# State-space groups: the high parts one head later, the sums of decays inside a unit, the masked sums behind it

## The chip, the cores and the metric

One core of a Trainium2 chip runs the whole program in one launch. The metric is the device time of a run in microseconds. Three runs of the kernel before took 2855.94, 2866.23 and 2868.21 us, median 2866.23. A further execution was recorded by the profiler, and all rows below come from it.

TensorE appears as PE, VectorE as DVE, ScalarE as ACT, GpSimd as POOL and SyncE as SP. Each works off its own instruction list in order, and the lists meet only in semaphores: an instruction waits until a counter has reached a number, and counts another one up when it is done.

## What is computed

The reference has two blocks of two layers each on 512 positions of width 1024: first two layers of convolution and retention, then, with 16 positions put in front (528), a state-space layer, a latent attention layer and two MLPs. The change touches the state-space layer only. Its core, for 8 groups of 4 heads, reads

```python
cb = einsum('bclgn,bcsgn->bcgls', c_c, b_c)
decay = exp(where(causal, a_cs[..., :, None] - a_cs[..., None, :], -inf))
y_diag = einsum('bcgjls,bcsgjp->bclgjp', cb * decay, xdt)
y_off = einsum('bclgn,bcgjpn->bclgjp', c_c, prev) * exp(a_cs)
y = y_diag + y_off + xs * d_skip
g = y * silu(z)
g = g * rsqrt(mean(g * g over the 256 channels of a group) + EPS)
out = (g * norm_g) @ w_out
```

where z, xs, b_in, c_in and dt are columns of h @ w_in, all but z and dt after a convolution of four taps and a silu; a_cs are running sums of dt * a inside a chunk, and prev are the states that earlier chunks leave behind.

## The kernel before

**Weights.** All weight matrices are cut into units of 1024 x 128. Matmuls take two-part numbers: each factor is split into a high part (rounded by ACT) and a low part (the rest, subtracted by DVE or POOL), and a product is three matmuls, high by high, low by high, high by low (`pe_unit`, line 357). A unit is 48 matmuls of 264 columns: 8 row tiles, 3 products, 2 halves of the 528 positions. For each unit SP loads 512 KB into one of two buffers, ACT writes the high parts (`act_split`, line 1070), and POOL the low parts (`pool_low`, line 337: a subtraction of two tiles in SBUF). ACT splits three units ahead of PE.

**The groups.** `pe_ssd`, `act_ssd` and `dve_ssd` are the lists of the three engines, written out by hand; nothing plans them. While the heads of group g are worked off, the input projections of group g+1 fill PE: unit 0 to 3 of the next group (B, C and the two halves of x) stand one in each head, units 4 and 5 (z) in the setup between groups. In the last group, parts of the output projection (`pe_ssd_out`) stand where the units were.

**One head on PE**, h = 0 to 3, in this order: the unit (or output unit); in head 0, the sum of squares of the last group (`pe_ssd_total`); the *sums* of head h+1 (`pe_ssd_a`, line 613: two bf16 matmuls that put the running sums of decays of head h+1 into PSUM, on all rows); the *Y* of head h (`pe_ssd_y`, lines 644 and 647: 22 small matmuls); the *masks* of head h+1 (`pe_ssd_mask`, lines 624 and 626: four bf16 matmuls that write the same sums once more, with -1e30 above the diagonal). The masks wait until ACT has read the sums (`decay1`), since they overwrite them. The Y of head 2 waits for the first skip of the group (line 637), for heads 2 and 3 use the PSUM bank of heads 0 and 1 again.

**One head on ACT** (`act_ssd_decays`): the exponential of the sums, sb_cdec (line 1239); after the masks, six exponentials for sb_part (line 1242); then a weight split. In head 1 there follow the inverse root of the last group's mean (`act_rsqrt`) and that group's *high parts* (`act_ssd_high`, line 1251, two instructions, each behind the normed y that DVE writes).

**One head on DVE**: the *weights* of head h (`dve_ssd_weights`, lines 1901 and 1904: sb_cdec times C, sb_part times C.B); in head 2 the *skip* (`dve_ssd_skip`, line 1912: y out of PSUM, plus d times x); the *lift* of the unit just finished (`dve_ssd_lift`, line 1816: out of PSUM, times the norm's scale); in head 0 the mean of the last group; in head 1 its Newton step and *normed* y (`dve_ssd_normed`, lines 1497 to 1501 and 1936), and its *low parts* (`dve_ssd_low`, line 1944, each behind ACT's high part); then the *convolution* of the unit (`dve_ssd_conv`, lines 1838 to 1847). The lift waits for the whole unit. The skip waits for the Y of heads 0 and 1, and for the low parts of the group before (`mix2`), which read the tile that it writes.

Of the kernel before, what the change touches and what calls it, by code (L numbers as in the profile page):

```python
# [86 lines left out]
def rs_group(g):  # L87
    return 22 + g
# [37 lines left out]
HG = 4  # L126
# [30 lines left out]
def halves(t):  # L157
    return t.rearrange("p (a c) -> p a c", a=2)
# [341 lines left out]
def pe_dt(g, e):  # L500

    pe_units_behind_norm(g, e, 2, (U_DT, U_SSD), (4, 0), True)
# [23 lines left out]
def pe_ssd_unit(g, e, grp, i, blocks=range(KT)):  # L526

    S = g.S
    u = U_SSD + GROUP * grp + i
    bank = (0, 2, 0, 2, 0, 0)[i]  # L530
    if blocks[0] == 0:
        if i == 0 and grp:
            e.wait_ge(S["z_in"], 2 * grp)
        if i == 1 and grp:
            e.wait_ge(S["state"], STEPS_OF_STATE * grp)
        if i == 1 and grp >= 2:
            e.wait_ge(S["mean"], rs_group(grp - 2))
        if 2 <= i < 5:
            e.wait_ge(S["lifted"], 4 * grp + i - 1)
        if i == 5:  # L540
            e.wait_ge(S["z_in"], 2 * grp + 1)
        e.wait_ge(S["w_lo"], u + 1)
    mm = pe_unit(g, e, u, bank, (g.h_hi, g.h_lo), plan=[(k, k, bank, k == 0, k == 7) for k in blocks])
    if blocks[-1] == KT - 1:
        mm.then_inc(S["unit"], 1)
# [58 lines left out]
def pe_ssd_a(g, e, grp, h):  # L604

    S = g.S
    n = HG * grp + h
    if h == 0:
        e.wait_ge(S["bt2"], grp + 1)
    else:  # L610
        e.wait_ge(S["decay2"], n)
    for half in range(2):
        mm = e.matmul(g.flat(6 * 512 + 248 + HALF * half, HALF), g.sel[0:96, n:n + 1].to_broadcast([96, P]),
                      g.rows[0:96, HALF * half:HALF * half + HALF], start=True, stop=True)
    mm.then_inc(S["a_row"], 1)


def pe_ssd_mask(g, e, grp, h):

    S = g.S  # L620
    n = HG * grp + h
    e.wait_ge(S["decay1"], n + 1)
    for half in range(2):
        e.matmul(g.flat(6 * 512 + 248 + HALF * half, HALF)[0:Q], g.sel[0:96, n:n + 1].to_broadcast([96, Q]),
                 g.rows[0:96, HALF * half:HALF * half + HALF], start=True, stop=False)
        mm = e.matmul(g.flat(6 * 512 + 248 + HALF * half, HALF)[0:Q], g.ident16[0:Q, 0:Q],
                      g.mask_t[0:Q, 0:Q].unsqueeze(1).to_broadcast([Q, NC // 2, Q]), start=False,
                      stop=True)
    mm.then_inc(S["masked"], 1)
# [61 lines left out]
def pe_ssd_out(g, e, m, half, tiles=range(KT)):  # L691

    S = g.S
    u, bank = U_SSD_OUT + OUT_UNITS.index((m, half)), OUT_BANKS[m]
    if tiles[0] == 0:
        e.wait_ge(S["w_lo"], u + 1)
        if half == 0:
            if m == 0:
                e.wait_ge(S["z_in"], 2 * GROUPS)
            elif m == 1:  # L700
                e.wait_ge(S["mean"], rs_group(GROUPS - 2))
            elif m == 2:
                e.wait_ge(S["skip"], 2 * GROUPS)
            elif m == 3:
                e.wait_ge(S["mean"], rs_group(GROUPS - 1))
            else:
                e.wait_ge(S["add"], ADD_SSD + (m - 3 if m < 7 else 6))
    for k in tiles:
        e.wait_ge(S["mix2"], KT * half + k + 1)
        mm = pe_unit(g, e, u, bank, (g.mix_hi, g.mix_lo),  # L710
                     plan=[(k, KT * half + k, bank, half == 0 and k == 0, half == 1 and k == KT - 1)])
    return mm


def pe_ssd(g, e):
    S = g.S
    pe_dt(g, e)
    for i in range(1, 4):
        pe_ssd_unit(g, e, 0, i)
    pe_dt_turn(g, e)  # L720
    pe_ssd_setup(g, e, 0)
    for grp in range(GROUPS):
        last = grp == GROUPS - 1
        for h in range(HG):
            if not last:
                pe_ssd_unit(g, e, grp + 1, h)
            elif h < 2:
                pe_ssd_out(g, e, h, 0).then_inc(S["unit"], 1)
            else:
                pe_ssd_out(g, e, h - 2, 1, range(6))  # L730
            if h == 0 and grp:
                e.wait_ge(S["state"], STEPS_OF_STATE * (grp + 1))
                pe_ssd_total(g, e, grp - 1, 2)
            if h < HG - 1:
                pe_ssd_a(g, e, grp, h + 1)
            pe_ssd_y(g, e, grp, h)
            if h < HG - 1:
                pe_ssd_mask(g, e, grp, h + 1)
        if not last:
            pe_ssd_setup(g, e, grp + 1)  # L740
    pe_ssd_out(g, e, 2, 0)
    e.wait_ge(S["decay2"], HG * GROUPS)
    pe_ssd_total(g, e, GROUPS - 1, 6)
    pe_ssd_out(g, e, 3, 0)
    pe_ssd_out(g, e, 0, 1, range(6, 8)).then_inc(S["unit"], 1)
    pe_ssd_out(g, e, 1, 1, range(6, 8)).then_inc(S["unit"], 3)
    pe_ssd_out(g, e, 2, 1).then_inc(S["unit"], 1)
    pe_ssd_out(g, e, 3, 1).then_inc(S["unit"], 1)
    for m, half in OUT_UNITS[8:]:
        pe_ssd_out(g, e, m, half).then_inc(S["unit"], 1)  # L750
# [322 lines left out]
def act_rsqrt(g, e, n, mean, rinv):  # L1073

    S = g.S
    e.wait_ge(S["mean"], n)
    e.activation(rinv, mean, ACT.Ln).then_inc(S["mean_ln"], 1)
    e.wait_ge(S["mean_ln"], n)
    e.activation(rinv, rinv, ACT.Exp, scale=-0.5).then_inc(S["rinv0"], 1)
# [174 lines left out]
def act_ssd(g, e):  # L1254
    S = g.S
    act_dt(g, e)
    for i in range(1, 4):
        act_split(g, e, U_SSD + i + LEAD)
    act_ssd_silus(g, e, 0)
    act_dt_end(g, e)  # L1260
    act_ssd_setup(g, e, 0)
    for grp in range(GROUPS):
        e.preload_act_table_set("natural_log_exp_and_others")
        for h in range(HG):
            act_ssd_decays(g, e, grp, h)
            if grp < GROUPS - 1 or h < HG - 1:
                act_split(g, e, U_SSD + GROUP * (grp + 1) + h + LEAD)
            if h == 1 and grp:
                act_rsqrt(g, e, rs_group(grp - 1), g.mean[:, 0:L], g.rinv[:, 0:L])
                act_ssd_high(g, e, grp - 1)  # L1270
        act_ssd_silus(g, e, grp + 1)
        if grp < GROUPS - 1:
            act_ssd_setup(g, e, grp + 1)
    act_ssd_squares(g, e, GROUPS - 1)
    e.preload_act_table_set("natural_log_exp_and_others")
    act_rsqrt(g, e, rs_group(GROUPS - 1), g.mean[:, 0:L], g.rinv[:, 0:L])
    act_ssd_high(g, e, GROUPS - 1)
    for u in range(U_SSD_OUT + 6, U_SSD_OUT + 10):
        act_split(g, e, u)
    act_add(g, e, ADD_SSD, 0, 3)  # L1280
    act_add(g, e, ADD_SSD, 1, 3)
    for m in range(2, KT):
        first = U_SSD_OUT + (8 + m if m < 4 else 2 * m + 4)
        for u in range(first, min(first + (1 if m < 4 else 2), U_MLP0 + LEAD)):
            act_split(g, e, u)
        act_add(g, e, ADD_SSD, m, 3)
# [676 lines left out]
def dve_ssd(g, e):  # L1963
    S = g.S
    e.wait_ge(S["unit"], U_DT + 1)
    e.tensor_tensor(halves(g.cbd[:, :]), g.both(4), halves(g.scale[:, :]),
                    ALU.mult).then_inc(S["dt_scaled"], 1)
    dve_ssd_lift(g, e, 0, 0)
    dve_dt(g, e)
    dve_ssd_lift(g, e, 0, 1)  # L1970
    dve_ssd_conv(g, e, 0, 0)
    dve_ssd_lift(g, e, 0, 2)
    dve_dt_rows(g, e)
    dve_ssd_conv(g, e, 0, 1)
    dve_ssd_lift(g, e, 0, 3)
    dve_ssd_conv(g, e, 0, 2)
    dve_dt_tokens(g, e)
    dve_ssd_conv(g, e, 0, 3)
    dve_ssd_setup(g, e, 0)
    for grp in range(GROUPS):  # L1980
        last = grp == GROUPS - 1
        for h in range(HG):
            dve_ssd_weights(g, e, grp, h)
            if h == 2:
                dve_ssd_skip(g, e, grp, 0)
            if not last:
                dve_ssd_lift(g, e, grp + 1, h)
            if grp:
                if h == 0:
                    dve_ssd_mean(g, e, grp - 1, 2)  # L1990
                if h == 1:
                    dve_ssd_normed(g, e, grp - 1)
                    dve_ssd_low(g, e, grp - 1)
            if not last:
                dve_ssd_conv(g, e, grp + 1, h)
        dve_ssd_skip(g, e, grp, 1)
        if not last:
            dve_ssd_setup(g, e, grp + 1)
    grp = GROUPS - 1
    dve_ssd_gated(g, e, grp, 0)  # L2000
    dve_ssd_gated(g, e, grp, 1)
    dve_ssd_mean(g, e, grp, 6)
    dve_ssd_normed(g, e, grp)
    dve_ssd_low(g, e, grp)
# [467 lines left out]
```

## Time and profile before

| | |
|---|---|
| median of three runs | 2866.23 us |
| profiled execution | 2863.25 us |
| its span, first to last instruction | 2861.4 us |
| mean granted clock of TensorE | 0.949 |
| PE matmul busy | 2715.2 us, 95% |
| PE weight load busy | 2310.3 us, 81% |
| DVE busy | 1189.6 us, 42% |
| ACT busy | 976.4 us, 34% |
| POOL busy | 925.5 us, 32% |

A share of busy time is a mean over the whole span; the state-space groups are the stretch from 1138 to 1593 us, a sixth of it. The time lines give the start and length of each instruction, and in brackets how long its engine had been idle and what released it. PE's matmuls are pipelined, so their lengths overlap and starts are the safer thing to read. POOL's 377 subtractions of 128x1024 take 2457 ns on average.

### The profile page before, as it was taken

The page shows a single profiled execution, that of the slowest core. Times are in us where ns is not written, and L with a number is a line of the kernel's source. Part 1 is how long each engine was busy: PE and PEld are TensorE (multiplying, and loading weights), DVE is VectorE, ACT ScalarE, POOL GpSimd, SP SyncE. Part 2 cuts the span into 40 slices and gives each one's busy share as a digit, 9 for nine tenths or more (in the row PEclk, how much of TensorE's full clock was granted, in tenths as well). Part 3 has the DMA queues.
Part 4 walks back from the last instruction along what each step waited for, and adds up shares of the span by engine and source line. Part 5 has one row for each costly group of instructions (what it writes and reads, how often), then busy time and mean ns, then how long its engine had stood idle before and what let it go on. Part 6 is the DMA issues. An engine that isn't in the chain of part 4 may idle for free.

```text
span 2861.4 us, 35969 instructions
## 1 busy us (share of the span) xinstructions
PE 2715.2 (95%) x15144; PEld 2310.3 (81%) x15144; DVE 1189.6 (42%) x1641; ACT 976.4 (34%) x1479; POOL 925.5 (32%) x381
## 2 busy tenths in 40 slices
PE   6999999899999987999999999999979999999999
PEld 4777778677777777999888999999957777778887
DVE  6444441444444237666666331112344444421111
ACT  3333333323333333444334332223333333433222
POOL 3343344333434432222222333444320000244443
PEclk9999999999999998999999999999976677999999
DMA  3233333222333221211121222332210000133332
GB/s 122 90 107 90 100 98 89 75 91 83 113 91 98 91 74 45 60 54 59 52 59 53 76 87 90 89 92 87 77 52 8 15 8 15 60 94 92 94 96 89
DMA packets 61328, 215.65 MB, mean 75 GB/s; under 512 B 8176, under 2 KB 8560, under 8 KB 61168
## 3 DMA queue, kind: packets, MB, share of 16 engines
q1 hardware_dynamic: 57248, 202.05, 23.5%
q10 hardware_dynamic: 3920, 11.31, 1.2%
q8 instruction: 120, 1.97, 0.3%
q14 instruction: 40, 0.33, 0.0%
HBM read 211.24 MB, written 2.10 MB: 75 GB/s over the span
## 4 chain that ended last, share of the span: by engine, by line
PE 89%; DVE 6%; ACT 2%; issue 2%; DMA 0%; POOL 0%; SPq 0%; ACTq 0%; DVEq 0%
PE psum L357 73%; PE psum L954 1%; PE psum L892 1%; PE psum L920 1%; PE psum L451 1%; PE psum L461 1%; PE psum L896 1%; PE psum L644 1%; PE psum L918 1%; PE psum L956 1%; PE psum L647 1%; PE psum L937 1%; PE psum L599 1%; PE psum L369 1%; PE psum L658 0%
## 5 line engine op out<-in xcount | busy, mean ns | idle before, releaser
L337 POOL TENSOR_TENSOR sb_w_lo<-sb_w_raw,sb_w_hi 128x1024 fp32r<-128x1024 f32 x377 | 925.3, 2457 | 1913.8 <-ACT sb_w_hi L1070 1913.6
L357 PE MATMUL psum<-sb_h_hi,sb_w_hi 128*128 128x512 f32 (+1 forms) x2648 | 827.6, 354 | 48.0 <-DVE sb_h_lo L1510 33.9
L357 PE MATMUL psum<-sb_h_lo,sb_w_hi 128*128 128x512 f32 (+1 forms) x2648 | 799.6, 344 | 0.0
L357 PE MATMUL psum<-sb_h_hi,sb_w_lo 128*128 128x512 f32 (+1 forms) x2648 | 796.3, 343 | 0.0
L1070 ACT ACTIVATE sb_w_hi<-sb_w_raw 128x1024 fp32r<-128x1024 f32 x377 | 395.5, 1054 | 612.3 <-PE psum L357 461.6
L357 PEld LDWEIGHTS psum<-sb_h_hi,sb_w_hi 128*128 128x128 f32 x2648 | 464.7, 193 | 120.1 <-issue 39.9
L357 PEld LDWEIGHTS psum<-sb_h_lo,sb_w_hi 128*128 128x128 f32 x2648 | 463.0, 192 | 62.8 <-issue 7.6
L357 PEld LDWEIGHTS psum<-sb_h_hi,sb_w_lo 128*128 128x128 f32 x2648 | 462.2, 192 | 56.1
L357 PE MATMUL psum<-sb_mix_hi,sb_w_hi 128*128 128x264 f32 (+1 forms) x1424 | 418.3, 339 | 11.5 <-DVE sb_mix_lo L2224 5.8
L357 PE MATMUL psum<-sb_mix_lo,sb_w_hi 128*128 128x264 f32 (+1 forms) x1424 | 416.0, 338 | 0.0
L357 PE MATMUL psum<-sb_mix_hi,sb_w_lo 128*128 128x264 f32 (+1 forms) x1424 | 414.1, 337 | 0.0
L357 PEld LDWEIGHTS psum<-sb_mix_hi,sb_w_hi 128*128 128x128 f32 x1424 | 246.1, 191 | 44.1 <-DVE sb_mix_lo L2224 6.9
L357 PEld LDWEIGHTS psum<-sb_mix_hi,sb_w_lo 128*128 128x128 f32 x1424 | 245.3, 191 | 27.6
L357 PEld LDWEIGHTS psum<-sb_mix_lo,sb_w_hi 128*128 128x128 f32 x1424 | 245.5, 191 | 27.3 <-issue 0.5
L2059 DVE TENSOR_TENSOR sb_resid<-sb_resid,psum 128x528 f32<-128x528 f32 (+1 forms) x64 | 44.6, 696 | 289.9 <-PE psum L357 289.9
L2049 DVE SCALAR_TENSOR_TENSOR sb_square<-psum,sb_scale 128x528 f32<-128x528 f32 (+1 forms) x64 | 44.7, 698 | 172.8 <-PE psum L357 172.8
L1309 ACT ACTIVATE sb_scaled<-sb_square 128x528 f32<-128x528 f32 (+1 forms) x64 | 40.9, 638 | 214.5 <-DVE sb_square L2049 214.5
L1392 ACT ACTIVATE sb_p<-psum,sb_neg_top,sb_rinv 128x144 f32<-128x144 f32 (+1 forms) x64 | 40.2, 629 | 204.4 <-DVE sb_neg_top L2202 204.3
L2053 DVE TENSOR_TENSOR sb_mix_lo<-sb_scaled,sb_mix_hi 128x528 fp32r<-128x528 f32 (+1 forms) x64 | 49.7, 777 | 84.6 <-ACT sb_mix_hi L1311 84.6
L2200 DVE TENSOR_REDUCE sb_top<-psum 128x1 f32<-128x144 f32 (+1 forms) x64 | 32.3, 505 | 109.5 <-PE psum L921 109.2
L1510 DVE SCALAR_TENSOR_TENSOR sb_h_lo<-sb_resid,sb_cols,sb_h_hi 128x512 fp32r<-128x512 f32 (+1 forms) x48 | 52.7, 1102 | 47.1 <-ACT sb_h_hi L1086 46.8
L1686 DVE TENSOR_TENSOR sb_ssq<-sb_ssq,sb_square 128x512 f32<-128x512 f32 x14 | 13.7, 979 | 127.0 <-ACT sb_square L1153 127.0
(269 smaller groups left out, 2671.9 us busy)
## 6 DMA issues: line engine op xcount, KB each, us to landing
sb_w_raw<-in_weights SPq DMA_DIRECT2D x377, 512.0 KB, 3.6
sb_decay<-in_decay ACTq DMA_DIRECT2D x16, 640.0 KB, 3.8
sb_resid<-in_x SPq DMA_DIRECT2D x4, 512.0 KB, 9.1
out<-sb_resid SPq DMA_DIRECT2D x8, 256.0 KB, 2.1
sb_table<-in_rope_table ACTq DMA_DIRECT2D x1, 264.0 KB, 3.6
sb_s<-in_positions ACTq DMA_DIRECT2D x1, 256.0 KB, 8.8
sb_cols<-in_cols ACTq DMA_DIRECT2D x1, 158.5 KB, 4.3
sb_ones<-in_ones ACTq DMA_DIRECT2D x1, 64.0 KB, 5.6
```

Source lines behind the costliest of these rows:

```text
L337: e.tensor_tensor(g.w_lo[:, u % 4, :], g.w_raw[:, u % 2, :], g.w_hi[:, u % 4, :].bitcast(F32), ALU.subtract).then_inc(S["w_lo"], 1)
L357: mm = e.matmul(g.psum[0:m, at + b, 0:wd], w[:, slot, P * i:P * i + m], xs[:, tile, c:c + wd], start=first and n == 0, stop=last and n == 2)
L369: mm = e.matmul(g.psum[:, 6 + b, 0:w], g.ones[:, :], g.square[:, m % 2, c:c + w], start=m == 0, stop=m == KT - 1)
L451: e.matmul(g.psum[:, 4 + j % 2, 0:WIDE1[j]], g.k[:, P * j:P * j + P], g.q[:, P * j:SEQ], start=True, stop=True).then_inc(S["scores"], 1)
L1070: e.activation(g.w_hi[:, u % 4, :], g.w_raw[:, u % 2, :], ACT.Copy).then_inc(S["w_hi"], 1)
L1309: e.activation(g.scaled[:, m % 2, c], g.square[:, m % 2, c], ACT.Square).then_inc(S["relu_sq"], 1)
L1392: e.activation(g.p[:, i % 2, 0:KEYS[t]], g.flat(at, KEYS[t]), ACT.Exp, bias=g.neg_top[:, n:n + 1], scale=g.q_scale(pair, h, t), accum_out= ...
L1510: e.scalar_tensor_tensor(g.h_lo[:, m, c], g.resid[:, m, c], g.gain(n, m), g.h_hi[:, m, c].bitcast(F32), ALU.mult, ALU.subtract).then_inc(S ...
L2049: e.scalar_tensor_tensor(part(g.square[:, m % 2, c]), product(k), 0.0, part(g.scale[:, c]), ALU.max, ALU.mult).then_inc(S["relu"], 1)
L2053: e.tensor_tensor(g.mix_lo[:, m, c], g.scaled[:, m % 2, c], g.mix_hi[:, m, c].bitcast(F32), ALU.subtract).then_inc(S["hidden"], 1)
L2059: e.tensor_tensor(r, r, product(k), ALU.add).then_inc(S["add"], 1)
L2200: e.tensor_reduce(g.top2[:, n:n + 1], g.flat(at, KEYS[t]), AX_X, ALU.max).then_inc(S["top_raw"], 1)
```

## The change

Three things move, nothing is added or taken away.

On PE each unit is cut in two halves of four row tiles. The sums of head h+1 stand between the halves (before: behind the unit), and the masks of head h+1 behind the unit (and behind the last group's sum of squares in head 0), ahead of the Y of head h (before: behind it). In heads 2 and 3 of the last group, where six tiles of an output unit were taken, it is three and three. On ACT the high parts of the last group go from the end of head 1 to the end of head 2. On DVE the low parts go from head 1 to head 2, behind the lift, and the skip of head 2 goes behind them. The semaphores and their numbers stay.

```diff
--- before.py
+++ after.py
@@ -723,19 +723,25 @@
         last = grp == GROUPS - 1
         for h in range(HG):
             if not last:
-                pe_ssd_unit(g, e, grp + 1, h)
+                pe_ssd_unit(g, e, grp + 1, h, range(4))
             elif h < 2:
-                pe_ssd_out(g, e, h, 0).then_inc(S["unit"], 1)
+                pe_ssd_out(g, e, h, 0, range(4))
             else:
-                pe_ssd_out(g, e, h - 2, 1, range(6))
+                pe_ssd_out(g, e, h - 2, 1, range(3))
+            if h < HG - 1:
+                pe_ssd_a(g, e, grp, h + 1)
+            if not last:
+                pe_ssd_unit(g, e, grp + 1, h, range(4, 8))
+            elif h < 2:
+                pe_ssd_out(g, e, h, 0, range(4, 8)).then_inc(S["unit"], 1)
+            else:
+                pe_ssd_out(g, e, h - 2, 1, range(3, 6))
             if h == 0 and grp:
                 e.wait_ge(S["state"], STEPS_OF_STATE * (grp + 1))
                 pe_ssd_total(g, e, grp - 1, 2)
             if h < HG - 1:
-                pe_ssd_a(g, e, grp, h + 1)
+                pe_ssd_mask(g, e, grp, h + 1)
             pe_ssd_y(g, e, grp, h)
-            if h < HG - 1:
-                pe_ssd_mask(g, e, grp, h + 1)
         if not last:
             pe_ssd_setup(g, e, grp + 1)
     pe_ssd_out(g, e, 2, 0)
@@ -1267,6 +1273,7 @@
                 act_split(g, e, U_SSD + GROUP * (grp + 1) + h + LEAD)
             if h == 1 and grp:
                 act_rsqrt(g, e, rs_group(grp - 1), g.mean[:, 0:L], g.rinv[:, 0:L])
+            if h == 2 and grp:
                 act_ssd_high(g, e, grp - 1)
         act_ssd_silus(g, e, grp + 1)
         if grp < GROUPS - 1:
@@ -1981,8 +1988,6 @@
         last = grp == GROUPS - 1
         for h in range(HG):
             dve_ssd_weights(g, e, grp, h)
-            if h == 2:
-                dve_ssd_skip(g, e, grp, 0)
             if not last:
                 dve_ssd_lift(g, e, grp + 1, h)
             if grp:
@@ -1990,7 +1995,10 @@
                     dve_ssd_mean(g, e, grp - 1, 2)
                 if h == 1:
                     dve_ssd_normed(g, e, grp - 1)
+                if h == 2:
                     dve_ssd_low(g, e, grp - 1)
+            if h == 2:
+                dve_ssd_skip(g, e, grp, 0)
             if not last:
                 dve_ssd_conv(g, e, grp + 1, h)
         dve_ssd_skip(g, e, grp, 1)
```

## Rows read from the trace of the kernel before

**Rows 1.** Windows: us, busy of PE, PEld, DVE, ACT, POOL, PEclk, DMA share, GB/s
```profile
1137.90:1189.60 51.70, 50.99 (x440) 48.93 (x440) 32.60 (x49) 21.35 (x45) 14.45 (x6) 1.00 0.21 62
...
1189.60:1541.80 352.20, 327.50 (x2682) 312.96 (x2682) 237.40 (x337) 142.16 (x294) 89.13 (x36) 0.97 0.18 55
...
1541.80:1593.00 51.20, 47.76 (x401) 45.41 (x402) 25.39 (x36) 20.14 (x44) 7.18 (x3) 1.00 0.11 32
```

**Rows 2.** Chain of waits, groups 0, 1 and 4: start us, us, what
```profile
1153.15 0.45 PE psum L644 x4
...
1161.66 0.45 PE psum L644 x4
...
1200.51 5.89 PE psum L357 x48
...
1212.53 7.37 PE psum L357 x48
...
1388.53 8.23 PE psum L357 x48
```

**Rows 3.** Time line of PE, groups 3, 7: start, us, instruction, idle before
```profile
1316.92 0.31 PE L624 MATMUL psum<-sb_rows,sb_sel 96*88 96x264 bf16 x1
...
1317.30 0.28 PE L626 MATMUL psum<-sb_mask_t,sb_ident 88*88 88x264 bf16 x1
...
1323.27 0.40 PE L613 MATMUL psum<-sb_rows,sb_sel 96*128 96x264 bf16 x2
...
1323.60 0.52 PE L644 MATMUL psum<-sb_part,sb_xdt 88*64 88x88 f32 x4
...
1328.91 0.45 PE L624 MATMUL psum<-sb_rows,sb_sel 96*88 96x264 bf16 x1 [3.41 <-ACT sb_cdec L1239]
...
1562.34 0.31 PE L624 MATMUL psum<-sb_rows,sb_sel 96*88 96x264 bf16 x1 [1.68 <-ACT sb_cdec L1239]
```

**Rows 4.** Time lines of ACT and POOL, group 3
```profile
1320.08 2.41 POOL L337 TENSOR_TENSOR sb_w_lo<-sb_w_raw,sb_w_hi 128x1024 fp32r<-128x1024 f32 x1 [7.89 <-ACT sb_w_hi L1070]
...
1327.11 1.32 ACT L1251 ACTIVATE sb_mix_hi<-sb_y 128x528 fp32r<-128x528 f32 x2 [5.90 <-DVE sb_y L1936]
...
1328.34 0.52 ACT L1239 ACTIVATE sb_cdec<-psum 128x440 f32<-128x440 f32 x1
```

**Rows 5.** Time line of DVE, group 3
```profile
1323.47 0.71 DVE L1816 TENSOR_TENSOR sb_lift<-psum,sb_scale 128x528 f32<-128x528 f32 x1 [3.68 <-PE psum L357]
...
1326.31 1.45 DVE L1936 SCALAR_TENSOR_TENSOR sb_y<-sb_y,sb_cols,sb_rinv 128x528 f32<-128x528 f32 x2
...
1327.79 1.39 DVE L1944 TENSOR_TENSOR sb_mix_lo<-sb_y,sb_mix_hi 128x528 fp32r<-128x528 f32 x2
...
1329.09 0.55 DVE L1838 TENSOR_SCALAR sb_ct<-sb_lift,sb_cols 128x528 f32<-128x528 f32 x1
...
1331.97 0.61 DVE L1901 TENSOR_TENSOR sb_cdec<-sb_cdec,sb_ct 128x440 f32<-128x440 f32 x1
...
1332.50 0.70 DVE L1904 TENSOR_TENSOR sb_part<-sb_part,sb_cbd 88x528 f32<-88x528 f32 x1
...
1333.12 0.75 DVE L1912 SCALAR_TENSOR_TENSOR sb_y<-sb_xs,sb_cols,psum 128x528 f32<-128x528 f32 x1
```

**Rows 6.** Time lines of DVE and POOL, three places where both run
```profile
937.65 2.39 POOL L337 TENSOR_TENSOR sb_w_lo<-sb_w_raw,sb_w_hi 128x1024 fp32r<-128x1024 f32 x1 [2.50 <-ACT sb_w_hi L1070]
...
937.71 2.88 DVE L1634 SCALAR_TENSOR_TENSOR sb_y<-sb_u,sb_cols,sb_y 128x512 f32<-128x512 f32 x1
...
1214.93 0.61 DVE L1901 TENSOR_TENSOR sb_cdec<-sb_cdec,sb_ct 128x440 f32<-128x440 f32 x1
...
1215.02 2.76 POOL L337 TENSOR_TENSOR sb_w_lo<-sb_w_raw,sb_w_hi 128x1024 fp32r<-128x1024 f32 x1 [9.62 <-ACT sb_w_hi L1070]
...
1215.46 2.89 DVE L1904 TENSOR_TENSOR sb_part<-sb_part,sb_cbd 88x528 f32<-88x528 f32 x1
...
1332.52 2.94 POOL L337 TENSOR_TENSOR sb_w_lo<-sb_w_raw,sb_w_hi 128x1024 fp32r<-128x1024 f32 x1 [10.03 <-ACT sb_w_hi L1070]
```

## The prediction

> **What bounds the kernel now.** I read the page's table of engines first, where PE is the one that hardly rests, so that only what PE waits for can matter; then the table of windows, one for each state-space group, the chain of waits, and last the time lines of PE, ACT, DVE and POOL over one group. Group 0 takes 51.70 us; groups 1 to 6 take 352.20 together, 58.70 each, at a mean granted clock of 0.97 instead of 1.00 [rows 1]. Of the 7.0 us between, 4.9 is one stall and its price; the rest is the sum of squares that group 0 lacks. The reader sees the price in the chain of waits: behind the stall the same 48 matmuls take 7.37 us instead of 5.89, in one group 8.23 [rows 2], since the clock that was granted is for a while the lower of its two levels (1.2 instead of 2.4 GHz). The stall itself is in PE's time line: the mask matmuls of head 2 start at 1328.91 after 3.41 us idle, released by ACT's sb_cdec [rows 3]. ACT's line shows why: sb_cdec of head 2 stands at 1328.34, right behind the high parts at 1327.11, which had waited for DVE's normed sb_y [rows 4, 5]. So 3.4 for the wait and 1.5 for the clock in each of six groups, and a wait of 1.68 in the last [rows 3].
>
> **What the change does to that stall.** The high parts go behind head 2's decays. ACT then reaches sb_cdec of head 2 as soon as its sums are there, half a unit before the masks, and the masks stand directly behind the unit. The wait of 3.4 us at the masks goes: certain, all six. What is late next is the point. Head 2's Y writes a bank that the skip reads, and waits for the skip. Before, the skip stood ahead of the lift of unit 2, so it was done while unit 2 ran (1333.12 [rows 5], four microseconds behind the start of the masks that precede that unit). Now it stands behind that lift and behind the two low parts. The lift waits for the end of unit 2, and Y comes right behind unit 2 and its masks. So a new wait of PE is put where there was none, and its length is that of DVE's queue.
>
> **The queue, step by step.** Let t be the start of the masks of head 2, right behind unit 1.
>
> DVE: the lift starts 0.20 after the first matmul behind a unit (1323.27 to 1323.47 [rows 3, 5]): t+0.20. From lift to normed 2.84 (to 1326.31): t+3.04. The two normed take 1.45, 0.77 each, so the second is due at t+3.72.
>
> POOL: mask to POOL's low part of the weights is 3.16 (1316.92 to 1320.08 [rows 3, 4]), through the exponentials and ACT's split: t+3.16. Before, this came 3.4 us later against DVE; now it falls between the two normed. The time lines of three meetings [rows 6] show what such a meeting costs. At 1215.02 POOL starts while DVE's sb_cdec (1214.93) runs: POOL ends 2.24 after that instruction's end (1215.54 to 1217.78), and DVE's next, with both inputs in SBUF, takes 2.89 instead of 0.70 and ends 0.57 after POOL. So POOL ends at t+3.81+2.24 = t+6.05, the second normed at t+6.62, and its follower starts 0.08 ahead of that (1332.50+0.70 against 1333.12 [rows 5]): t+6.54.
>
> Then conv of unit 1, 2.88 (1329.09 to 1331.97): t+9.42; the two weights 0.53 and 0.62 (1332.50, 1333.12): the lift of unit 2 at t+10.57, the first low part 0.62 later (0.71 less the same overlap): t+11.19, the second 0.68 later: t+11.87.
>
> PE: one head to the next takes 8.51 without a stall (1153.15 to 1161.66 [rows 2]). The new order has one change between bf16 and fp32 matmuls more in a head. Sums and change take 0.33 (1323.27 to 1323.60), two matmuls 0.25 of it (the masks 0.38 for three steps), so a change is 0.08; I take 0.10, bounds 0 and 0.24. The masks of head 3 start at t+8.61, Y of head 2 could start 0.59 behind (0.38+0.13+0.08): t+9.20. DVE, due to lift at t+8.81, is there at t+10.57.
>
> POOL again, for head 3: t+8.61+3.16 = t+11.77, once more between two DVE instructions with two SBUF inputs, the low parts at t+11.19 and t+11.87. The margin is 0.10. [Rows 6] say how the order decides: a DVE start 0.02 ahead of POOL passes (1332.50 against 1332.52, 0.70 long [rows 5]), one 0.06 behind is held (937.71 against 937.65, 2.88 long). So the second low part is held: first ends t+11.90, POOL t+14.14, second low t+14.71. The skip reads what it writes behind: start t+14.74, 0.75 long, t+15.49, and 0.05 to PE (ACT's 1328.86 to 1328.91): Y at t+15.54. The new wait is 15.54-9.20 = 6.3 us where the old was 3.4.
>
> **The sum.** Groups 1 to 6: 6.3-3.4 = +2.9, and 0.1 a head for the changes of type, +0.3: +3.2 each, +19.2 together. The clock's price I leave as it is, 1.5 a group; a wait of 6 us in this stretch is not in the trace, the nearest are these six. Its bounds are 0 and 2.4 a group (the dearest of the six units behind a stall, 8.23 less 5.89 [rows 2]), so -9 to +5 on the sum; I stay with the row. Group 0 has no low parts, but its skip is now behind the lift too: 0.20+0.62+0.75+0.05 against 0.59 is +1.0, and +0.3. Last group: no lift; the fifth tile of its output unit needs the first low part, which POOL holds (t+3.16 to t+5.55, +0.57) until t+6.1, where PE arrives at t+5.6: a wait of 0.5 for the 1.68 that goes, -1.2, and +0.3. In all +19.6. Around the span lie 2 us (2863.25 against 2861.4) that do not change. 2863.25+19.6 = 2882.9; the profiled execution is 3 us below the median of the runs, so by the median 2885.8. I say 2884.
>
> Hidden, so at nothing: sb_cdec of head 1 now meets POOL as well (2.2 us on DVE), but its Y comes some 2 us after DVE is through; ACT's high parts end at about t+7.4, before the masks of head 3; the splits come some 2 us earlier, which the weights' DMAs, two slots ahead, allow. If PE came sooner there, the first would cost what is left of it, some tenths.
>
> The Trainium skill (Perfetto Trace Analysis, GPSIMD Engine Instruction) advises to treat the span that a profile reports for a GpSimd instruction as unreliable. By it a margin of 0.10 us against a POOL start proves nothing, and the sum would be that of rival 1. The held and passed DVE instructions of [rows 6], whose spans are not POOL's, fall on the right sides of POOL's recorded start down to 0.06, so I hold to the rows.
>
> **Rivals.** (1) The second low part slips in ahead of POOL: it needs 0.10 us more on PE's way to the masks of head 3 (three changes of type that no row shows in this order), or 0.10 less on DVE's. Then low ends t+12.58, skip t+13.36, Y t+13.41: a wait of 4.2. Per group 4.2-3.4+0.3 = +1.1, 6.6 together, with the ends +7: 2870 to 2873. For it: the margin. Against: each step has a row, and outside the slow stretches the rows of the six groups repeat to some 0.02 us. (2) Faster: POOL does not hold DVE at the normed and low parts, as where it meets instructions that read PSUM or start first. DVE is then in time for the lift at t+8.81, low ends at t+10.83, Y starts at t+11.66: a wait of 2.5. With the clock's fall still there -0.6 a group, without it -2.1 (the wait of 1.68 left the clock of the last group at 1.00, those of 3.41 did not [rows 1]): -3 to -12 in all, 2851 to 2863. It decides as soon as both meetings stay away. Against: the normed and low parts have two inputs in SBUF like those that were held in [rows 6]. (3) The change doesn't take the wait: something else of ACT still stands ahead of sb_cdec of head 2. The split and the inverse roots are done 4 us before; then it would be 2866 plus the new wait, above 2895.
>
> **How the numbers follow.** Forecast 0.50; rival 1 0.25; groups divided between these two 0.08; rival 2 0.10; longer than forecast, rival 3 or a dearer clock 0.07. The range: 2860 takes in rival 1 with its errors and leaves rival 2's lower half out, 2892 the forecast with a dearer clock; outside about 0.15. About 0.5% (14 us) is what a measurement of this kernel can tell from no change. The forecast lies above 2880.6 in nine of ten cases (a cheaper clock is the tenth); with the longer cases and part of the divided ones slower is 0.50, faster, the lower end of rival 2, 0.05, same 0.45.
>
> **What would show it.** In the time line of PE no idle time ahead of the masks of head 2, but before Y of head 2, released by DVE's skip: 6.3 us in groups 1 to 6, 1.0 in group 0. DVE: the second normed and the second low part of each group some 2.9 long or, as a pair, over 3; if only the first is, rival 1 holds, if neither, rival 2. Groups 1 to 6 take 61 to 62 us each. Wrong outright: no wait for the skip at all.

## The result, and the profile after

The changed kernel took 2887.07 us (median of six runs, 2879.36 to 2892.82) beside 2868.3 for the kernel before on the same chip: ratio 1.0069, 95% interval 1.0048 to 1.0091. The forecast was 2884 in 2860 to 2892. The sum came out near, but not by its own terms, and in that it was lucky: the new wait is 4.2 us in five groups of six and not 6.3, which is rival 1, while the clock's price and stretches that the change does not touch made up for it. Timed once more with another set of runs the ratio was 1.0049 (1.0034 to 1.0064).

The profiled execution of after has a span of 2881.6 us, 20.2 more than before. The windows of the same stretches (us, busy of PE, PEld, DVE, ACT, POOL, granted clock, DMA share, GB/s: group 0, groups 1 to 6, the last group and the rest of the layer, the attention stage):

```profile
1137.93:1191.03 53.10, 51.38 (x440) 49.26 (x440) 38.86 (x49) 21.38 (x45) 14.86 (x6) 1.00 0.21 60
1191.03:1554.38 363.35, 333.46 (x2682) 318.31 (x2683) 260.04 (x337) 142.82 (x294) 96.75 (x36) 0.95 0.18 53
1554.38:2071.33 516.95, 509.31 (x4126) 505.64 (x4126) 143.37 (x181) 160.90 (x224) 194.55 (x81) 0.99 0.28 83
2153.89:2478.63 324.74, 303.01 (x1289) 229.35 (x1290) 140.17 (x232) 112.93 (x256) 14.21 (x6) 0.70 0.03 10
```

And the last two stretches of the kernel before, which were not shown:

```profile
1541.81:2058.04 516.23, 507.25 (x4126) 503.75 (x4126) 142.28 (x181) 161.06 (x224) 194.92 (x81) 1.00 0.28 83
2140.28:2458.51 318.23, 295.63 (x1289) 224.19 (x1290) 139.94 (x232) 112.93 (x256) 14.06 (x6) 0.72 0.03 11
```

Against [rows 1], with the edges that these windows use for before (51.72 and 352.22), group 0 costs 1.4 us more, groups 1 to 6 together 11.1, the last group and the rest of the layer 0.7: 13.2 us. Of the 0.7, the last group takes 0.9 less, and the code behind it, which the change does not touch, 1.6 more. So the changed code itself costs 11.6 where the forecast's terms give 19.6. The other 7 of the 20.2 lie behind the layer, 6.5 of them in attention, at a granted clock of 0.70 instead of 0.72.

What PE waited for in the layer's groups (total us, times, longest) after the change:

```profile
PE psum L644 <- DVE sb_y L1919: 26.7, 7, 4.6
PE psum L624 <- ACT sb_cdec L1245: 5.7, 8, 0.7
```

The waits of 3.41 at the masks of head 2 [rows 3] are gone: what is left at the masks is 0.7, once a group at head 0. In their place Y waits for the skip: 1.0 in group 0, and 25.7 in the six others: 4.2 in five of them, 4.6 in group 6. The time lines of group 3 show how it comes about (start, us, instruction, idle before; PE, then POOL, then DVE):

```profile
1329.12 0.28 PE L624 MATMUL psum<-sb_rows,sb_sel 96*88 96x264 bf16 x1
...
1342.56 0.70 PE L644 MATMUL psum<-sb_part,sb_xdt 88*64 88x88 f32 x3 [4.23 <-DVE sb_y L1919]
```

```profile
1332.24 2.94 POOL L337 TENSOR_TENSOR sb_w_lo<-sb_w_raw,sb_w_hi 128x1024 fp32r<-128x1024 f32 x1 [5.68 <-ACT sb_w_hi L1076]
1340.82 3.04 POOL L337 TENSOR_TENSOR sb_w_lo<-sb_w_raw,sb_w_hi 128x1024 fp32r<-128x1024 f32 x1 [5.63 <-ACT sb_w_hi L1076]
```

```profile
1332.17 3.59 DVE L1943 SCALAR_TENSOR_TENSOR sb_y<-sb_y,sb_cols,sb_rinv 128x528 f32<-128x528 f32 x2
1335.68 0.55 DVE L1845 TENSOR_SCALAR sb_ct<-sb_lift,sb_cols 128x528 f32<-128x528 f32 x1
...
1338.56 0.61 DVE L1908 TENSOR_TENSOR sb_cdec<-sb_cdec,sb_ct 128x440 f32<-128x440 f32 x1
...
1339.70 0.70 DVE L1823 TENSOR_TENSOR sb_lift<-psum,sb_scale 128x528 f32<-128x528 f32 x1
1340.32 1.31 DVE L1951 TENSOR_TENSOR sb_mix_lo<-sb_y,sb_mix_hi 128x528 fp32r<-128x528 f32 x2
1341.74 0.77 DVE L1919 SCALAR_TENSOR_TENSOR sb_y<-sb_xs,sb_cols,psum 128x528 f32<-128x528 f32 x1
```

With t = 1329.12, the start of the masks of head 2, the reader can lay the forecast's queue beside it: normed at t+3.05 (forecast 3.04), POOL at t+3.12 (3.16), the pair of normed 3.59 long because the second is held, convolution t+6.56 (6.54), weights t+9.44 (9.42), lift t+10.58 (10.57), low parts t+11.20 (11.19). POOL's next comes at t+11.70 (11.77), the second low part some 0.12 behind it, as forecast (0.10). But the pair of low parts takes 1.31: the second was not held. POOL was (3.04 long instead of 2.41 [rows 4]), and so Y comes 2.1 earlier than forecast.

### The profile page after: what moved, and what is told of

Same layout as the page of the kernel before. It is cut to its first block, busy times and chain, and to the rows that moved or that the text cites. A ratio compares the mean times of both kernels' runs of the same rounds, so it can differ in the third digit from the quotient of the medians.

```text
span 2881.6 us, 35969 instructions
## 1 busy us (share of the span) xinstructions
PE 2731.0 (95%) x15144; PEld 2320.4 (81%) x15144; DVE 1219.8 (42%) x1641; ACT 977.0 (34%) x1479; POOL 933.0 (32%) x381
## 3 DMA queue, kind: packets, MB, share of 16 engines
q1 hardware_dynamic: 57248, 202.05, 23.6%
## 4 chain that ended last, share of the span: by engine, by line
PE 88%; DVE 8%; ACT 2%; issue 2%; DMA 0%; POOL 0%; SPq 0%; ACTq 0%; DVEq 0%
PE psum L357 71%; PE psum L960 1%; PE psum L926 1%; PE psum L898 1%; PE psum L451 1%; PE psum L461 1%; PE psum L644 1%; PE psum L902 1%; PE psum L924 1%; PE psum L647 1%; PE psum L962 1%; PE psum L943 1%; DVE sb_y L1943 1%; PE psum L599 1%; PE psum L369 1%
## 5 line engine op out<-in xcount | busy, mean ns | idle before, releaser
L357 PEld LDWEIGHTS psum<-sb_h_lo,sb_w_hi 128*128 128x128 f32 x2648 | 460.7, 191 | 63.2 <-issue 7.5
L644 PE MATMUL psum<-sb_part,sb_xdt 88*64 88x88 f32 x384 | 62.5, 264 | 26.7 <-DVE sb_y L1919 26.7
L1248 ACT ACTIVATE sb_part<-psum,sb_neg_a 88x88 f32<-88x88 f32 x192 | 45.9, 328 | 78.8 <-PE psum L626 78.8
```

What stands on the lines that cost most here:

```text
L357: mm = e.matmul(g.psum[0:m, at + b, 0:wd], w[:, slot, P * i:P * i + m], xs[:, tile, c:c + wd], start=first and n == 0, stop=last and n == 2)
L644: mm = e.matmul(out, g.xdt[0:Q, j, 64 * h:64 * h + 64], g.part[0:Q, h % 2, Q * j:Q * j + Q], start=True, stop=j == 0)
L1248: a = e.activation(g.part[0:Q, h % 2, Q * j:Q * j + Q], g.flat(at + Q * j, Q)[0:Q], ACT.Exp, bias=g.neg_a[0:Q, j, n:n + 1])
```

## The experiments

All runs are compared by what their traces show of the three stretches of the layer (group 0; groups 1 to 6; last group and rest, 920.17 us in all before) and by their timed ratio. The wait is PE's at Y of head 2, a mean over groups 1 to 6 (in the kernel before, and with the PE part alone, the wait at the masks of head 2). The three stretches are given as the difference from the first profiled execution of the kernel before; the unchanged code in the last of them alone moves that sum by 1.6 from one execution to another, as shown below. Two rows rest on one timed run and have no ratio.

| kernel | wait | groups 1 to 6, us (clock) | three stretches | ratio (95%) |
|---|---|---|---|---|
| before | 3.4 | 352.2 (0.97) | 0 | 1 |
| before, again | 3.4 | 352.2 (0.97) | +1.6 | one run |
| changed | 4.3 | 363.4 (0.95) | +13.2 | 1.0069 (1.0048 to 1.0091) |
| changed, again | 4.3 | 363.4 (0.95) | +13.2 | 1.0049 (1.0034 to 1.0064) |
| POOL's part cut | 2.5 | 347.1 (0.97) | -4.7 | 0.9999 (0.9985 to 1.0013) |
| 256 columns ahead of the low parts | 6.6 | 375.4 (0.94) | +23.6 | 1.0076 (1.0056 to 1.0096) |
| 64 columns ahead of the low parts | 6.4 | 375.0 (0.94) | +23.4 | one run |
| skip ahead of lift | 3.6 | 357.4 (0.96) | +6.2 | 1.0026 (1.0012 to 1.004) |
| convolutions behind | 0.7 | 327.4 (1.00) | -25.4 | 0.9938 (0.9921 to 0.9955) |
| ACT and DVE part alone | 4.5 | 362.1 (0.95) | +15.5 | 1.0099 (1.0084 to 1.0114) |
| PE part alone | 5.5 | 368.2 (0.94) | +19.6 | 1.0062 (1.0036 to 1.0088) |
| PE as before, DVE reordered | 0.5 | 324.1 (1.00) | -24.7 | 0.9935 (0.9912 to 0.9958) |
| skip between low parts | 0 | 323.6 (1.00) | -28.4 | 0.9912 (0.9893 to 0.9931) |
| the same, last group as changed | 0 | 323.6 (1.00) | -27.6 | 0.9911 (0.9896 to 0.9925) |

**Is it POOL that holds DVE?** Line 337, in the units concerned:

```diff
-e.tensor_tensor(g.w_lo[:, u % 4, :], ...
+i = u - U_SSD - GROUP - LEAD
+c = 8 if 0 <= i < GROUP * (GROUPS - 1) and i % GROUP in (2,) else 8 * P
+e.tensor_tensor(g.w_lo[:, u % 4, 0:c], ...
```

> The changed kernel, with POOL's low part of the weights cut from 1024 to 8 of its columns for the one unit in each of groups 1 to 6 whose low part is formed between head 2's two normed instructions; the other 1016 columns of that low part are left out, so the products with them are. Theory (POOL's instruction holds DVE's second normed for 2.2 us, and all of DVE behind it, the skip included): the second normed takes 0.7 instead of 2.9, everything behind it comes about 2.1 earlier until DVE waits for the end of unit 2 at the lift, and PE's wait for the skip ahead of head 2's Y falls from 4.2 to about 2.4 us; groups 1 to 6 shorter by 1.8 to 2.5 each, 11 to 15 us in all, more if the clock comes back earlier. Rival (DVE's own queue is too long, POOL's meeting only coincides): the second normed stays near 2.9 and the wait at 4.2, time within 3 us of the changed kernel.

The time lines of POOL and DVE in group 3 of that run:

```profile
1327.32 0.75 POOL L339 TENSOR_TENSOR sb_w_lo<-sb_w_raw,sb_w_hi 128x8 fp32r<-128x8 f32 x1 [5.68 <-ACT sb_w_hi L1078]
```

```profile
1327.25 1.45 DVE L1945 SCALAR_TENSOR_TENSOR sb_y<-sb_y,sb_cols,sb_rinv 128x528 f32<-128x528 f32 x2
```

The pair of normed takes 1.45 as in [rows 5], and the wait falls to 2.5. Groups 1 to 6 are 16.3 us shorter than in the changed kernel: 1.8 each in wait, 0.9 in clock. So POOL's one instruction there is worth more (16.3 in these groups) than the change loses in them (11.1).

**Which order decides?** A memset of 256 columns of a scratch tile ahead of the low parts, and in a second run one of 64 columns:

```diff
 if h == 2:
+    e.memset(g.nudge[:], 0.0)
     dve_ssd_low(g, e, grp - 1)
```

> The changed kernel, with one more DVE instruction in groups 1 to 6: a memset of 256 columns of a scratch tile ahead of the two low parts of head 2 (about 0.26 us by the 498 ns of the one of 528 columns). It changes no result. It moves both low parts some 0.26 later, so that the second comes 0.3 to 0.4 behind POOL's start instead of 0.1. Theory (the second low part was let through only because it came first in fact, by a margin that the records of POOL's start do not resolve): now it is held, takes 2.9 instead of 0.7, and the wait of head 2's Y grows from 4.2 to 6.4 to 6.7 us, the length that was forecast; groups 1 to 6 longer by 2.2 to 2.6 each, 13 to 20 us in all with the clock. Rival (a low part at this place is not held by POOL at all, whatever its order): the wait grows by the memset alone, to 4.5, and the time by some 2 us.

> As the run with the memset of 256 columns ahead of the low parts, with 64 columns: the low parts come about 0.1 us later than in the changed kernel, so that the second is recorded about 0.2 behind POOL's start, between the 0.08 to 0.12 that passed and the 0.34 that was held. It changes no result. Theory (the start recorded for POOL lies about 0.1 off the moment that decides): the second low part is held, the wait 6.1 to 6.3 us, groups of 62 to 63. Rival (a pair of low parts is let through as one as long as the first runs when POOL asks, and 0.2 is still early enough): it passes and the wait is 4.3, groups of 60 to 61.

With 256 columns the first low part starts 0.28 later, the second is held in all six groups, and the wait is 6.6. With 64 columns it is held too: the wait is 6.4 (38.4 us in six), and groups 1 to 6 take 62.0 to 63.2 each. The pair of low parts of group 3 there, for 1.31 in the changed kernel:

```profile
1344.31 3.42 DVE L1952 TENSOR_TENSOR sb_mix_lo<-sb_y,sb_mix_hi 128x528 fp32r<-128x528 f32 x2
```

By the records the 64 columns move little: counted from the masks, the first low part starts 0.07 to 0.08 later and the second 0.02 to 0.03, and POOL where it did. In the changed kernel the second low part starts 0.08 to 0.12 behind POOL's recorded start in the six groups (0.12 in group 3) and passes every time; with the 64 columns it starts 0.10 to 0.13 behind (0.13 in group 3, where 0.2 had been expected) and is held every time. The two ranges overlap, so the recorded distance does not tell one from the other. Whether these few hundredths decide or the memset that now stands in front, no run separates. The forecast's 6.3 was thus very near, and held, the pair costs about what it said. The timed ratio does not show all of it: with 256 columns groups 1 to 6 are 12.0 us longer than in the changed kernel (the expectation's 13 to 20 counted on a dearer clock), but the ratio is hardly higher.

**What of DVE's queue is on the path?** Order of DVE in head 2 alone:

```diff
 dve_ssd_weights(g, e, grp, h)
+if h == 2:
+    if grp:
+        dve_ssd_low(g, e, grp - 1)
+    dve_ssd_skip(g, e, grp, 0)
 if not last:
     dve_ssd_lift(g, e, grp + 1, h)
...
-    if h == 2:
-        dve_ssd_low(g, e, grp - 1)
-if h == 2:
-    dve_ssd_skip(g, e, grp, 0)
```

> The changed kernel, with DVE's order in head 2 changed alone: the two low parts of the group before and the skip of head 0's pair stand ahead of the lift of unit 2 instead of behind it. It changes no result. Theory (the wait is DVE's queue from the held normed on, and the lift is 0.62 of it, since DVE is late for unit 2's end): the wait of head 2's Y falls from 4.2 to about 3.6 in groups 1 to 6 and goes in group 0 (1.0 before); the low parts come 0.6 earlier, clear of POOL; about 0.6 a group, 4 to 8 us in all. Rival (what matters is only that the skip waits for the end of unit 2 through the lift): the wait goes altogether, 4 a group, 25 us or more in all.

The wait falls by the lift's 0.6, as the theory had it, and goes in group 0; 7.0 us over the three stretches. Then with the convolution of unit 1 out of the queue as well; that of unit 2, which stood behind the skip, goes to head 3 to make room:

```diff
 if not last:
+    if h == 2:
+        dve_ssd_conv(g, e, grp + 1, 1)
+    if h == 3:
+        dve_ssd_conv(g, e, grp + 1, 2)
     dve_ssd_lift(g, e, grp + 1, h)
...
-if not last:
+if not last and h in (0, 3):
     dve_ssd_conv(g, e, grp + 1, h)
```

> As in the run with the skip ahead of the lift, and two convolutions moved as well: in head 2 the convolution of unit 1 goes behind the skip (2.9 us of DVE out of the way of the low parts and the skip), and that of unit 2 goes behind head 3's weights. It changes no result. Theory (the wait is the sum of DVE's queue: held normed 2.9, convolution 2.9, weights 1.2, low parts 1.3, skip 0.75): with the convolution out of the way the skip ends about 3.6 us earlier, the wait of head 2's Y falls to 0.7 at most, the clock stays at its upper level, groups 1 to 6 take 54 to 56 us instead of 60.6, and the kernel is faster than the one before the change: 2835 to 2850 us. Rival (the delay is only passed on: lift of unit 2 and the convolutions now come late for head 3 and for the next group): a new wait of 2 to 4 us stands ahead of the next group's sums or units, and the time is 2865 to 2885.

Groups of 54.6 us at a clock of 1.00 and a wait of 0.7. The wait fell by the 2.9 of that one convolution: it was the queue. POOL still holds the second normed there. With the skip between the low parts (it then waits for `mix2` to reach `2 * grp - 1 + c`):

> As the run with the convolutions moved, and in head 2 the skip between the two low parts (it waits for the first alone, which is the one that reads the tile it writes). It changes no result. Theory (the 0.7 us that was left there is the queue of low parts and skip): the second low part, 0.6, leaves the path, the wait at head 2's Y falls to 0.1, groups 1 to 6 from 54.57 to 53.9 to 54.0 us, 4 us in all. Rival (something else ends last there, as ACT's high parts that the low parts wait for): the wait stays at 0.5 to 0.7 and so do the groups.

No wait is left there, and groups of 53.9. The same once more, with the skip of the last group alone behind both low parts again:

> As the run with the skip between the two low parts, but in the last group, where the second part of the output waits for the low parts, the skip behind both. It changes no result. Theory: groups 0 to 6 as there (52.0 and 53.9 each), the last group 24.7 instead of 25.4, so 0.8 us shorter than there, which the timed runs cannot tell; ratio 0.988 to 0.993. Rival (the wait is only handed on to the skip's reader): last group unchanged.

The last group is 0.8 shorter (34.43 against 35.21), as expected. Its whole stretch is not (516.92 against 516.13), but no new wait stands there: the unchanged code behind it takes 482.49 at a clock of 0.99 instead of 480.92 at 1.00, a difference that the kernel before also shows between two executions (below).

**Which part of the change costs?**

> The ACT and DVE parts of the change alone: high parts, low parts and skip as changed, the order of the matmuls as before. It changes no result. Theory (the new wait comes from DVE's order, the skip behind lift and low parts, and not from the order of the matmuls): no wait ahead of the masks of head 2, but 4 to 5 us ahead of head 2's Y in groups 1 to 6, groups of 59 to 61 us, 5 to 15 us slower than before in all. POOL's low part now falls on the convolution of unit 1 instead of the second normed, which costs DVE the same 2.2. Rival (the cost comes from the new order of the matmuls): at most 1 us of wait, groups under 56 us, faster than before by 15 us or more.

> The PE part of the change alone: sums of the next head inside the unit and masked sums behind the unit, with the high parts, low parts and skip as before. It changes no result. Theory (the masks' wait is the chain lift, inverse root, normed, high parts, sb_cdec behind the end of unit 1, 5.6 us in the rows of before, of which Y of head 1 used to cover 1.9 and no longer does): the wait ahead of the masks of head 2 grows from 3.4 to about 5.5 us, no wait for the skip, groups 1 to 6 longer by 2 to 4, 13 to 25 us slower than before. Rival (the sums inside the unit let sb_cdec come earlier, which shortens the wait): the wait falls below 3 us and the kernel is not slower.

Each part alone loses, by its own wait: 4.5 at Y for the one, 5.5 at the masks for the other. In the first POOL falls on the convolution (2.79 for 0.77), as expected. It also costs 2.6 in the last group (37.90 for 35.31), where the output unit waits 2.6 for the low part; that I had not expected, and its ratio lies above its stretches. Then the matmuls' order of before under the reordered DVE:

> The order of the matmuls as before, ACT as changed, and DVE in head 2: weights, first low part, skip, second low part, convolution of unit 1, lift of unit 2 (the convolution of unit 2 behind head 3's weights). It changes no result. Theory (the whole gain of the run with the convolutions moved is in ACT's and DVE's order, the new order of the matmuls only costs its changes of type, 0.3 a group): no wait at the masks of head 2, 0.3 to 0.6 us at its Y, groups 1 to 6 of 53.8 to 54.4 us, the last group as it was before less 1.5, so the state-space stages 25 to 29 us shorter than before. Rival (the masked sums must stand directly behind the unit, or DVE's weights of head 2 come too late): 1.5 us or more of wait at Y of head 2, or a wait at the masks; groups of 55 us and more.

Groups of 54.0 with a wait of 0.5: what gains is ACT's and DVE's order. The last group loses 3.4 there against before, to the same wait of 2.6, where 1.5 less had been expected. Against the run with the new order of matmuls and no wait, 53.93 to 54.0-0.5 gives 0.4 a group for the changes of type.

**Scatter, or the change?**

> The changed kernel once more, nothing edited. In its first profiled execution the attention stage, whose code the change does not touch, took 324.74 us against 318.23 before, 6.5 of the 20.2 that the two profiled executions differ by; in the other profiled runs it took 318 to 332 without order. Theory (that difference is scatter of the granted clock from one execution to the next): the state-space groups repeat within 1.5 us (the wait ahead of head 2's Y 4.2 again), while the attention stage differs from 324.74 by several us, and the ratio to the kernel before lies between 1.004 and 1.008. Rival (the change fixes the clock in that stage): 324 to 326 us again.

> The kernel before once more, nothing edited, for a second profiled execution. Theory (scatter): the state-space groups repeat (group 0 51.7, groups 1 to 6 352), the attention stage differs from the 318.23 of the first by several us. Rival (fixed by the kernel): 318 to 319 again.

The attention stage in the second profiled execution of the kernel before:

```profile
2140.39:2451.75 311.36, 287.86 (x1290) 217.69 (x1291) 139.90 (x232) 113.14 (x256) 14.07 (x6) 0.74 0.04 11
```

Groups 0 to 6 repeat to 0.1 us in both kernels. Attention in the kernel before does not (311.4 after 318.2); in the changed kernel it repeated, against the theory (324.8 after 324.7). Over all fourteen profiled executions, the same instructions take 311.4, 318.1 to 318.7 (five), 324.7 to 325.2 (five), 328.6 and 331.5 to 331.6 (two), at granted clocks of 0.74 to 0.68. The levels do not follow the length of the layer: 318 stands with the longest and with one of the shortest, 331.5 with a kernel that is faster and one that is slower than before.

The code behind the last group does not repeat in the kernel before either. Cut at the first output unit behind the heads, that kernel's last group takes 35.31 in both executions, but what follows 480.92 in the one and 482.52 in the other. The changed kernel takes 34.44 and 482.51. Here the code behind the last group in the second execution of the kernel before, and the last group of the changed kernel:

```profile
1577.19:2059.71 482.52, 476.09 (x3840) 474.35 (x3840) 123.23 (x156) 146.11 (x187) 187.93 (x78) 0.99 0.29 86
```

```profile
1554.38:1588.82 34.44, 33.21 (x287) 31.28 (x287) 20.18 (x27) 14.90 (x37) 7.18 (x3) 1.00 0.16 47
```

## Why the prediction came out where it did

**The wait at the masks goes, and the skip is late next:** right, in all seven groups, and the queue up to the second low part to 0.07 us.

**The second low part is held:** wrong; this is the step that failed. It passed, POOL was held instead, and the wait is 4.2 for 6.3. The margin was as forecast (0.08 to 0.12 for 0.10), the rule by which it was read was not. From an instruction held at 0.06 behind POOL [rows 6] I took it that whoever is recorded first comes first. For this pair the recorded starts do not tell: 0.08 to 0.12 behind POOL passes (six of six, and six of six in the second execution), 0.10 to 0.13 behind the 64 columns is held (six of six). Why it passes stays open. Rival 1 asked for 0.10 us that it would have to find on PE or DVE; it needed none. By the Trainium skill (Perfetto Trace Analysis, GPSIMD Engine Instruction) the span recorded for a GpSimd instruction is not to be relied on. The trace agrees in so far as the order of the recorded starts was the wrong guide here; that the wait came out as rival 1 had it (4.2) is not explained by that. What the rows do bear out is the size of a meeting: the second normed 2.90 instead of 0.77, and POOL 2.2 behind the end of the one that ran.

**The clock's price stays as it is:** mis-sized, 1.5 a group taken for before and after. Group length less wait less the 53.93 of the kernel without a wait is 1.4 us at a wait of 2.5, 2.0 at 3.6, 2.3 at 4.3 and 2.0 at 6.6, and nothing at 0.7. Before it was 58.70-53.54-3.41 = 1.75 (53.54 being the groups with the old order of matmuls, 54.01, less their 0.47). So +0.6 a group, where the forecast has none, and the changes of type +0.4 for the forecast's 0.3. The 2.3 is what the forecast's upper bound comes to (8.23 less 5.89 is 2.34, not 2.4). The chain of waits of the changed kernel shows where the price sits now (start us, us, what; head 1 without and head 2 behind the wait in group 3, then the unit behind Y in group 2):

```profile
1321.15 0.45 PE psum L644 x4
...
1322.98 3.13 PE psum L357 x24
...
1342.56 0.85 PE psum L644 x4
...
1346.04 6.07 PE psum L357 x48
```

```profile
1285.20 7.31 PE psum L357 x48
```

In group 3 Y takes 1.83 in the one head and 3.48 in the other, and the unit behind it 6.07, hardly more than the 5.89 of [rows 2]. Group 3 is the cheapest of the six: in the others Y is as long and the unit takes 6.79 to 7.44. Over Y and unit together the granted clock is 0.82 in group 3 and 0.71 in group 2. So the lower clock falls on Y first, and in five of six groups on the unit as well. With +0.9 for the wait that makes 1.9 a group and 11.1 in six, where the forecast had 3.2 and 19.2, and rival 1 1.1 and 6.6.

**Group 0:** +1.4 for a forecast of 1.3. **Last group:** -0.9 (34.44 for 35.31), as forecast: its wait at the masks went, and the output unit's for the low part was 0.3, for 0.5 forecast. That its stretch to the end of the layer is 0.7 longer comes from the 1.6 behind it, which lie between the two executions of the kernel before too.

**The rest does not change:** this held for the median only so far as can be told. The changed code gives 11.6 and the three stretches 13.2; by the ratios, the second set of timed runs gives 14.1 (9.8 to 18.4), the first 19.8 (13.8 to 26.1). In the profiled pair 6.5 of the other 7 are the attention stage. That executions of one kernel differ there is shown by the kernel before; that the change shifts it to the longer levels more often is not shown and not excluded.

**Rival 2,** POOL not holding DVE at all, gave a wait of 2.5 and 2851 to 2863. With POOL's instruction cut the wait was 2.5 and the three stretches 4.7 shorter, within its -3 to -12 (the timed ratio, 0.9999, shows none of it): the arithmetic holds, its condition was not met.

## What to carry to other kernels

Moving a wait is a gain only if what it is moved to can bear it: list what stands on the other engine's queue from the event that opens it to the instruction that is waited for, and take out what nobody waits for (here a convolution of 2.9 us) before the order of matmuls is touched. Done so, with the skip between the low parts, the same change is 0.9% faster than the kernel before instead of 0.5 to 0.7% slower. A step that hangs on a tenth of a microsecond between two engines is worth two forecasts, not one: a nudge on the chip showed the other of the two here.

## What was not expected of the hardware

Recorded starts of DVE and POOL do not order a meeting by one threshold: a DVE instruction recorded 0.06 behind POOL was held [rows 6], the second low part passed at 0.08 to 0.12, and behind the 64 columns it was held at 0.10 to 0.13. By the Trainium skill (SBUF — State Buffer, Who interferes with whom) the contended port is an exclusive lock; that the loser waits for the whole instruction agrees with the 2.85 to 2.90 of the held ones. Which request comes first is what the records do not resolve at this distance. POOL's own lengths say as much: free it takes 2.41 [rows 4], and in group 3 of the changed kernel it ends 2.2 behind the second low part (1340.82+3.04 against 1340.32+1.31), so about 0.2 of its recorded time was done before the low part held it up. That is an estimate from these rows; a distance of 0.1 falls inside it.

An instruction that reads one tile and a column was held as well: the convolution's first step behind the skip, which ends 0.3 behind POOL's end in all six groups of the changed kernel. In group 3, against 0.55 for the same step free of POOL at 1335.68:

```profile
1342.42 1.73 DVE L1845 TENSOR_SCALAR sb_xs<-sb_lift,sb_cols 128x528 f32<-128x528 f32 x1
```

And a stage of unchanged code, attention, came in steps of some 3 to 7 us from one profiled execution to another. What sets the step stays open.
